# A first FFN chunk computed in the order in which x and the weights land, with the S5 preparation at other steps

### Which function is being tuned?

```python
def _rmsnorm(x, g):
    y = x * lax.rsqrt(jnp.mean(x * x, axis=-1, keepdims=True) + EPS) * g

def _ffn_half(x, g, w_gu, w_down):
    h = _rmsnorm(x, g)
    gate, up = jnp.split(h @ w_gu, 2, axis=-1)
    return (jax.nn.silu(gate) * up) @ w_down

for i in range(DEPTH):                       # DEPTH = 2
    x = x + 0.5 * _ffn_half(x, norm_g[i, 0], ffn_w_gate_up[i, 0], ffn_w_down[i, 0])
    h = _rmsnorm(x, norm_g[i, 1])
    m = _s5_mixer(h, ...) if i == 0 else _conv_mixer(h, ...)   # diagonal SSM, then gated convolution
    x = x + m
    x = x + 0.5 * _ffn_half(x, norm_g[i, 2], ffn_w_gate_up[i, 1], ffn_w_down[i, 1])
y = _rmsnorm(x, final_norm_g)
```

### What does the change do?

The first chunk of part 0 takes its (j, n) units in the order of `FIRSTSEQ`, with the sums of squares of n = 1 and 2 between them; GpSimd asks for weight pieces 1 to 4 after parts of x and not after all of it. The angle tables and the powers come at later steps (powers from step 22, not 16). The squares of part 1 come at steps 59 and 71, not 71 and 83, and its normalisation is spread over steps 79 to 94. At steps 59 and 71 VectorE does its part of the preparation ahead of the down groups, where at the last step of other chunks it does it after twelve of them.

```diff
-ANGS = [2, 5, 8, 11, 14]
+ANGS = [5, 8, 14, 18, 20]
+ANGD = {4: 3, 6: 4, 9: 5, 13: 6, 14: 7, 16: 8, 17: 9, 19: 10}
+REST = [12, 15, 18, 21]
+POW0 = 22
+FIRST = (0, 0, 0)
+FIRSTSEQ = [(None, 0), (0, 0), (None, 1), (1, 0), (0, 1), (None, 2), (1, 1), (2, 0), (2, 1), (0, 2), (1, 2), (2, 2),
+            (3, 0), (3, 1), (3, 2)]
+FIRSTUNIT = [e for e in FIRSTSEQ if e[0] is not None]
...
-            adds(0, 1, m, self.piece[("dn", 0, 5 if m < 5 else 6, 0, 0)])
+            adds(0, 1, m, self.piece[("dn", 0, 4 if m < 5 else 5, 0, 0)])
...
         for p in range(n):
-            if p == 0:
-                for i in range(2):
-                    G.wait_ge(self.ld_xa[i], 16)
-            if p == 1:
-                for i in range(2, 12):
-                    G.wait_ge(self.ld_xa[i], 16)
+            for i in (range(0, 2), range(2, 4), range(4, 6), range(6, 8), range(8, 12))[p] if p < 5 else ():
+                G.wait_ge(self.ld_xa[i], 16)
...
-        for n in range(3):
-            self.pe_start(n)
...
+    def pe_ffn_first(self):
+        f, c, h = FIRST
+        for j, n in FIRSTSEQ:
+            if j is None:
+                self.pe_start(n)
+                continue
+            P = self.piece[("gu", f, c, h, j)]
+            if n == 0:
+                self.wait_piece(P)
+            wv = self.wbf[P % NWBF][:, :].rearrange("p (h k c) -> p h k c", h=2, k=KT)
+            self.pe_acc(self.g[("gate", f, c, h, j, n)], wv[:, 0], h, n, j == 0)
+            self.pe_acc(self.g[("up", f, c, h, j, n)], wv[:, 1], h, n)
...
+            if (f, c, h) == FIRST and i == 1:
+                self.act_start(2)
+            if (f, c, h) == FIRST and i == 2:
+                self.act_start_rstd(2)
...
-        if s in (71, 83):
-            for m in (range(5) if s == 71 else range(5, KT)):
+        if s in (59, 71):
+            for m in (range(5) if s == 59 else range(5, KT)):
                 A.wait_ge(self.ld_xb[m], 16)
                 self.act_square(0, 1, m)
-        self.act_norm(0, 1, s - 82)
+        self.act_norm(0, 1, s - 73)
...
-                if not (kind in ("s5", "prep") and j * 3 + n == 11):
-                    self.dve_slot(kind, arg, s)
+            late = kind == "s5" or (kind == "prep" and s not in (59, 71))
+            if not (late and i == 11):
+                self.dve_slot(kind, arg, s)
+            if (f, c, h) == FIRST and i == 2:
+                self.dve_start(2)
...
-            if i == 12 and kind in ("s5", "prep"):
+            if i == 12 and late:
                 self.dve_slot(kind, arg, s)
...
-        if s < 12 and s % 3 < 2:
-            self.dve_angles(3 + s // 3 * 2 + s % 3)
-        elif 12 <= s < 16:
-            self.dve_consts_rest(s - 12)
-        if 80 <= s < 85:
-            self.dve_consts_s0(s - 80)
-        if 88 <= s < 94:
-            self.dve_norm(0, 1, range(4 * (s - 88), 4 * (s - 87)))
+        if s in ANGD:
+            self.dve_angles(ANGD[s])
+        if s in REST:
+            self.dve_consts_rest(REST.index(s))
+        if 79 <= s < 86:
+            self.dve_norm(0, 1, range(s - 79, s - 78))
+        elif 86 <= s < 95:
+            self.dve_norm(0, 1, range(7 + 2 * (s - 86), min(24, 9 + 2 * (s - 86))))
+        if 91 <= s < 96:
+            self.dve_consts_s0(s - 91)
```

More of the change, by code:

```diff
@@ L301, in ffn @@
                 piece(("gu", f, c, h, j), base + j)
-                for n in range(3):
[L303 to L306, removed]
+            for j, n in FIRSTSEQ if (f, c, h) == FIRST else [(j, n) for j in range(4) for n in range(3)]:
+                if j is None:
+                    group(("norm", 0, 0, n), self.a_ln, n + 1)
+                    continue
+                u = self.tu[("hid", f, c, h, j, n)] = len(self.tu)
+                group(("gate", f, c, h, j, n), self.a_t, u + 1)
+                group(("up", f, c, h, j, n), self.d_t, u + 1)
+                if n == 2:
+                    ends(("gu", f, c, h, j))
             for i in range(2):
@@ L357, in conv @@
                 adds(5, h, m, self.piece[("zo", h, m // 2)] + 1)
-        for n in range(3):
-            group(("norm", 0, 0, n), self.a_ln, n + 1)
         for h in range(NH):
@@ L412, in _number @@
                     bgroup(("pt", it - 1, i), self.a_mb, 4 * (it - 1) + i + 1)
+            if it == 3:
+                norm(0, 1)
             if it < 4:
@@ L415, in _number @@
                     bgroup(("pk", it, i), self.d_rp, 2 + 2 * it + i + 1)
-        norm(0, 1)
         norm(1, 0)
@@ L798, in pe_ffn @@
         T = self.nc.tensor
-        start = (f, c, h) == (0, 0, 0)
-        if c == 0 and not start:
+        start = (f, c, h) == FIRST
+        if start:
+            self.pe_ffn_first()
+        elif c == 0:
             self.wait_norm((0, 2, 3, 5)[f], h)
-        for j in range(4):
+        for j in range(4 if not start else 0):
             P = self.piece[("gu", f, c, h, j)]
@@ L806, in pe_ffn @@
             for n in range(3):
-                self.pe_acc(self.g[("gate", f, c, h, j, n)], wv[:, 0], h, n, start and j == 0)
+                self.pe_acc(self.g[("gate", f, c, h, j, n)], wv[:, 0], h, n)
                 self.pe_acc(self.g[("up", f, c, h, j, n)], wv[:, 1], h, n)
@@ L830, in pe_prep @@
     def pe_prep(self, s):
-        self.pe_norm(0, 1, s - 82)
-        it, k = divmod(s - 16, 16)
+        self.pe_norm(0, 1, s - 73)
+        it, k = divmod(s - POW0, 16)
         if it < 0:
@@ L978, in act @@
         A.activation(T["mag8"][:], T["lr"][:], AF.Exp, scale=8.0).then_inc(self.a_c, 1)
-        for n in range(3):
+        for n in range(2):
             self.act_start(n)
[L981 to L985, removed]
+            self.act_start_rstd(n)
         for h in range(NH):
@@ L1019, in act_start, with act_start_rstd @@
                          self.x[:, 0, 2 * i:2 * i + 2, n0:n0 + nsz], AF.Square).then_inc(self.a_sqs, 1)
+    def act_start_rstd(self, n):
+        A = self.nc.scalar
+        n0, nsz = PC[n]
         A.wait_ge(self.pe_grp, self.done("norm", 0, 0, n))
@@ L1115, in act_ffn @@
         A = self.nc.scalar
[L1116 to L1123, removed]
+        for i, (j, n) in enumerate(FIRSTUNIT if (f, c, h) == FIRST else [(j, n) for j in range(4) for n in range(3)]):
+            nsz = PC[n][1]
+            u = self.tu[("hid", f, c, h, j, n)]
+            A.wait_ge(self.pe_grp, self.done("gate", f, c, h, j, n))
+            self.act_tmp(u)
+            A.activation(self.tmp[u % 4][:, 0:nsz], self.bank(self.g[("gate", f, c, h, j, n)])[:, 0:nsz],
+                         AF.Silu).then_inc(self.a_t, 1)
+            self.act_slot(*self.slot_of(f, c, h, i))
+            if (f, c, h) == FIRST and i == 1:
+                self.act_start(2)
+            if (f, c, h) == FIRST and i == 2:
+                self.act_start_rstd(2)
         if (f, c, h) == LAST:
@@ L1134, in act_prep @@
         A = self.nc.scalar
-        if s in (71, 83):
-            for m in (range(5) if s == 71 else range(5, KT)):
+        if s in (59, 71):
+            for m in (range(5) if s == 59 else range(5, KT)):
                 A.wait_ge(self.ld_xb[m], 16)
                 self.act_square(0, 1, m)
-        self.act_norm(0, 1, s - 82)
+        self.act_norm(0, 1, s - 73)
+        if s == ANGS[0]:
+            T = self.s5s
+            A.wait_ge(self.d_c, 5)
+            A.activation(T["sn"][:], T["u"][:], AF.Sin).then_inc(self.a_c, 1)
+            A.activation(T["au"][:], T["u"][:], AF.Abs).then_inc(self.a_c, 1)
+            A.wait_ge(self.a_c, 5)
+            A.activation(T["cs"][:], T["au"][:], AF.Sin, bias=self.halfpi[:], scale=-1.0).then_inc(self.a_c, 1)
         if s in ANGS:
@@ L1263, in dve @@
         self.dve_start(1)
-        self.dve_start(2)
         for h in range(NH):
@@ L1364, in dve_ffn @@
             V.wait_ge(self.pe_grp, self.done("down", pf, pc, ph, 7, 2))
[L1365 to L1372, removed]
-                if not (kind in ("s5", "prep") and j * 3 + n == 11):
-                    self.dve_slot(kind, arg, s)
+        for i, (j, n) in enumerate(FIRSTUNIT if (f, c, h) == FIRST else [(j, n) for j in range(4) for n in range(3)]):
+            n0, nsz = PC[n]
+            u = self.tu[("hid", f, c, h, j, n)]
+            V.wait_ge(self.a_t, u + 1)
+            V.wait_ge(self.pe_grp, self.done("up", f, c, h, j, n))
+            V.tensor_tensor(self.hid[:, j, n0:n0 + nsz], self.bank(self.g[("up", f, c, h, j, n)])[:, 0:nsz],
+                            self.tmp[u % 4][:, 0:nsz], ALU.mult).then_inc(self.d_t, 1)
+            kind, arg, s = self.slot_of(f, c, h, i)
+            late = kind == "s5" or (kind == "prep" and s not in (59, 71))
[3 more added lines that the diff above has]
+                self.dve_start(2)
         for i, (m, n) in enumerate(self.downs(f, c, h)):
             n0, nsz = PC[n]
-            if i == 12 and kind in ("s5", "prep"):
+            if i == 12 and late:
                 self.dve_slot(kind, arg, s)
```

### What does the profiler show before the change?

How to read it: one execution, slowest core, us unless ns; L and a number is a source line. 1 busy time by engine, 2 the same in 40 slices (tenths; PEclk the granted TensorE clock), 3 DMA queues, 4 the chain that set the end, 5 groups by cost and what they waited for, 6 DMA issues and landing times.

```text
span 3311.9 us, 62729 instructions; the slowest of 8 cores (3309.7 to 3311.9 us)
## 1 busy us (share of the span) xinstructions
PE 3273.2 (99%) x21644; PEld 2079.7 (63%) x21644; DVE 1865.7 (56%) x4077; ACT 724.1 (22%) x1358; POOL 451.2 (14%) x529
## 2 busy tenths in 40 slices
PE   8999999999999999999999999999999999999997
PEld 6666666666666666666666666666666666666665
DVE  7777677756677666443454445344757444444345
ACT  4222313223222323111211112111221211121113
POOL 0001300002200022000200011000221200020001
PEclk9999999999999999999999999999999999999999
DMA  8765688774677643444444444444344444445443
GB/s 184 147 107 83 119 146 134 125 115 71 117 132 121 107 81 60 77 85 71 69 73 75 67 70 77 72 75 72 64 77 73 71 74 74 68 95 104 74 74 80
DMA packets 197024, 302.90 MB, mean 91 GB/s; under 512 B 97520, under 2 KB 134000, under 8 KB 196720
## 3 DMA queue, kind: packets, MB, share of 16 engines
q0 software_dynamic: 62640, 227.08, 43.5%
q1 hardware_dynamic: 132448, 69.58, 8.4%
q10 hardware_dynamic: 1632, 2.23, 0.3%
HBM read 497.92 MB, written 30.06 MB: 159 GB/s over the span
## 4 chain that ended last, share of the span: by engine, by line
PE 94%; DVE 2%; POOL 1%; DMA 1%; issue 1%; ACT 1%; SPq 0%; DVEq 0%; ACTq 0%; POOLq 0%
PE ps L785 63%; PE ps L824 27%; PE ps L959 2%; DVE sb_xn L1340 1%; POOL sb_rstd L688 1%; DMA sb_x<-xT 1%; PE ps L914 0%; PE ps L910 0%; DVE sb_x L1327 0%; PE ps L892 0%; PE ps L774 0%; SPq L640 0%; DMA w_ys<-sb_U 0%; DVE sb_hid L1370 0%; DVE sb_x L1382 0%
## 5 line engine op out<-in xcount | busy, mean ns | idle before, releaser
L785 PE MATMUL ps<-sb_xn,sb_wbf 128*128 128x408 bf16 (+1 forms) x14208 | 2209.5, 317 | 1.0 <-DVE sb_ze L1586 0.5
L785 PEld LDWEIGHTS ps<-sb_xn,sb_wbf 128*128 128x128 bf16 x14208 | 1383.4, 98 | 790.8 <-issue 3.2
L1370 DVE TENSOR_TENSOR sb_hid<-ps,sb_tmp 128x408 bf16<-128x408 f32 (+1 forms) x768 | 409.6, 535 | 1147.8 <-PE ps L785 1015.7
L824 PE MATMUL ps<-sb_hid,sb_wbf 128*128 128x408 bf16 (+1 forms) x6144 | 958.3, 317 | 8.6 <-DVE sb_hid L1370 5.6
L1382 DVE SCALAR_TENSOR_TENSOR sb_x<-ps,sb_x 128x408 f32<-128x408 f32 (+1 forms) x1536 | 765.2, 532 | 139.4 <-PE ps L824 87.1
L1121 ACT ACTIVATE sb_tmp<-ps 128x408 f32<-128x408 f32 (+1 forms) x768 | 359.9, 473 | 2126.9 <-PE ps L785 2118.3
L824 PEld LDWEIGHTS ps<-sb_hid,sb_wbf 128*128 128x128 bf16 x6144 | 600.2, 98 | 355.8 <-issue 16.4
L659 POOL DMA_DIRECT2D sb_wbf<-wpc x432 | 232.5, 540 | 2753.1 <-PE ps L785 1901.5
L688 POOL TENSOR_TENSOR sb_rstd<-sb_rstd,sb_sq 128x1088 f32<-128x1088 f32 x72 | 180.0, 2500 | 50.7 <-ACT sb_sq L1040 44.1
L1340 DVE SCALAR_TENSOR_TENSOR sb_xn<-sb_x,sb_small,sb_rstd 128x408 bf16<-128x408 f32 (+1 forms) x264 | 143.7, 590 | 0.0
L1040 ACT ACTIVATE sb_sq<-sb_x 128x1088 f32<-128x1088 f32 x84 | 92.7, 1108 | 97.6 <-POOL sb_rstd L688 54.5
(11 more groups left out here) (175 smaller groups left out, 900.5 us busy)
## 6 DMA issues: line engine op xcount, KB each, us to landing
sb_wbf<-wpc POOLq DMA_DIRECT2D x432, 512.0 KB, 7.1
sb_cs<-w_cs SPq DMA_DIRECT2D x20, 408.0 KB, 6.3
sb_x<-xT SPq DMA_DIRECT2D x8, 544.0 KB, 16.4
w_xs<-sb_xn SPq DMA_DIRECT2D x16, 272.0 KB, 6.8
sb_U<-w_xs SPq DMA_DIRECT2D x128, 34.0 KB, 4.4
sb_xn<-w_ys SPq DMA_DIRECT2D x128, 34.0 KB, 6.3
yT<-sb_x SPq DMA_DIRECT2D x8, 544.0 KB, 8.9
sb_mc<-w_mc SPq DMA_DIRECT2D x20, 216.0 KB, 5.8
```

Of the source, the lines that this page charges most:

```text
L785: mm = T.matmul(self.bank(g)[:, 0:nsz], w[:, k, :], self.xn[:, h, k, n0:n0 + nsz], start=(k == 0), stop=(k == KT - 1))
L824: mm = T.matmul(self.bank(g)[:, 0:nsz], wv[kk // 2][:, kk % 2, m * 128:(m + 1) * 128], self.hid[:, kk, n0:n0 + nsz], start=(kk == 0), stop ...
L1370: V.tensor_tensor(self.hid[:, j, n0:n0 + nsz], self.bank(self.g[("up", f, c, h, j, n)])[:, 0:nsz], self.tmp[u % 4][:, 0:nsz], ALU.mult).th ...
```

### How long did it take before?

| | |
|---|---|
| median of 3 runs | 3312.99 us (3312.92 to 3313.39) |
| the profiled execution | 3312.92 us, span of its slowest core 3311.9 us |
| TensorE busy | 3273.2 us, 99% of the span |
| VectorE busy | 1865.7 us, 56% |
| ScalarE busy | 724.1 us, 22% |
| GpSimd busy | 451.2 us, 14% |
| share of TensorE in the chain that ended last | 94% |

### What was predicted before the run?

The prediction took TensorE, busy for 99% of the span, to bound the kernel. 3313.0 us plus 1.5 for the start and 0.5 for weight piece 5, less 4.4 for the collision, gave 3310.6 us, range 3305.5 to 3315.0.

### Faster or slower?

New time over old: 1.0027, so close to no change.

The changed kernel takes 3322.4 us, the kernel before on the same chip 3313.2 us: a ratio of 1.0027, 95% interval 1.0018 to 1.0037, so 9.1 us slower. Predicted were 3310.6 us, within 3305.5 to 3315.0. All times from here on are medians of the undisturbed runs, where the cores of both dies had the same clock.

A forecast was written before the change was run, and what follows sets the result against it.

The forecast's parts named there:

- Moving this step of VectorE ahead of the down groups keeps it clear of GpSimd's adds: about 4.4 us less: At 296 us: a VectorE multiply slowed to 2.56 us, TensorE's 2.58 us wait and slow matmuls go; about 4.4 us less.
- my strongest way to the slower side: Earlier weight requests delay x, piece 5 lands late, GpSimd's adds hit another step, the stall stays: about 3316.5 us; no own chance.
- The rest of the moved preparation runs beside a busy TensorE and costs nothing: Preparation steps other than the VectorE step moved ahead of the down groups: hidden beside busy TensorE, 0 us in the sum.
- the sum: Whole kernel: 3313.0 + 1.5 + 0.5 - 4.4 = 3310.6 us; the 4.4 covers a wait and 18 matmuls taking 4.67, not 2.8.
- the early start: First gate and up: first unit begins at about 24 us, not 29.8, yet they end near 61.5, 1.5 us later than before.
- the sums of squares between the units: Start: sums for n = 1 and n = 2, formerly filling waiting time, go between units and take 3.4 and 2.4 us.
- the wait for the second xn: Start: unit (0, 1) waits for VectorE's eight xn, 4.5 us after a new rstd, partly hidden; about 3 us lost.
- The terms that I gave (27, 3.4, 2.8, 3, 2.8, 2.4 and 22): Start: first unit's end, n = 1 sum, a unit, xn wait, a unit, n = 2 sum, nine units left; said to end near 61.5.
- The first unit: Start of gate and up: begins at about 24 us when its weight piece lands, takes 2.8 us, ends near 27.
- The late request for weight piece 5: Start: piece 5 is asked for only after (0, 2), which may cost another 0.5 us.

### Why was the prediction wrong?

**The main cause.** The changed kernel is 9.1 us slower because TensorE waits twice between 288 and 336 us, 3.09 and 2.54 us, and runs matmuls behind these waits at half clock (granted clock 0.50): behind the first on seven of the eight cores, behind the second on two. With both waits taken out of the changed kernel it took 3314.2 us where the kernel before took 3314.0; with only the first taken out 3318.9, with only the second 3319.0. The balance: the two waits and the slow matmuls behind them cost 8.8 us. The kernel before had one such wait, of 2.58 us, and was 3.4 us faster without it. So the waits make 5.4 of the 9.1 us, and 3.7 us are lost at the other new steps, of which more below.

**"Moving this step of VectorE ahead of the down groups keeps it clear of GpSimd's adds: about 4.4 us less" was the step that failed.** The price of a collision was near, the direction was not. The kernel before with just this step moved behind the adds took 3310.6 us against 3314.0, 3.4 us less (the interval just reaches no change; in the trace the stretch around it became 4.4 us shorter on the slowest core and 2.7 on most). But the change moved it to the other side, where GpSimd arrives at once: at step 71 the squares are now those of tiles 5 to 7, whose first can be added alone, where tiles 0 and 1 both had to be squared before the first add. GpSimd began at 289.02 us, the VectorE step ran from 288.4, and two of its instructions took 2.67 and 2.57 us in place of 0.28. At step 59, where two squares still come first, the same move did keep VectorE clear: its step ended just as the first add began, at 244.77 us. The collision at step 71 was also dearer than the old one: it met two whole adds and VectorE was late by about 4.7 us, where before it met the rest of one add and one whole one (1.42 and 2.56 us, late by about 3.4); TensorE waited 3.09 us and not 2.58. A stall that stays was part of my strongest way to the slower side, at 3316.5 us, and I gave it too little chance. Yet with this wait alone left in, the changed kernel took 3319.0 us, and 3322 needed the second wait.

**"The rest of the moved preparation runs beside a busy TensorE and costs nothing" failed too.** TensorE itself has parts in the preparation and stands in their order. The norm of part 1, moved from step 86 to 77, holds ScalarE for 6.2 us with its two table loads of 1.28 us. It now stands in front of a chain of VectorE's power step 78, ScalarE's copy of its result at 79 and TensorE's product with it at 80, which stood at step 74 before. TensorE waited 2.54 us for that copy. With TensorE's products of this quarter two steps later the wait was gone, and the kernel was 5.1 us slower than the one before in place of 9.1. The Trainium skill's page "ScalarE: Activation LUTs" (section "What ACT_TABLE_LOAD costs") gives about 1283 ns for the load, as this trace shows, and 1380 ns more for a drain; here the load starts 0.01 us behind the instruction before it and the next one 0.02 us behind the load (324.57 to 324.58, 325.86 to 325.88 us), so that drain isn't seen.

**The clock was counted for the gain and left out of the risk.** The slow matmuls were in the sum as 1.9 us for one wait. On the slowest core after, the stretch with the two waits took 56.5 us; the same kernel without them takes 45.8. Of these 10.7 us, 5.6 are waiting. The core with the same two waits whose clock stayed up took 52.0, so 4.5 us are slow matmuls, most of them the 2.9 that the 72 matmuls behind the first wait took longer and the 1.6 of the 32 behind the second. The last 0.6 is in part a product that the kernel without the waits makes one chunk later. So each us of waiting cost 1.8 on the slowest core.

**The start was right in kind, and its terms partly off.** I expected the early start to be spent by the sums of squares between the units and by the wait for the second xn, with the first gate and up ending at 61.5 us, 1.5 later. The terms that I gave (27, 3.4, 2.8, 3, 2.8, 2.4 and 22) add up to 63.4 and not to 61.5, a slip of 1.9 us. It began at 23.8 us (24 predicted) and ended at 60.3. The first unit took 4.9 us and not 2.8, for a reason that stays open: the granted clock reads 1.00 there. The two sums took 2.05 and 1.30 us and not 3.4 and 2.4, the waits for the second xn came to five times 0.22 us and not 3, and the last nine units took 21.4 us and not 22. The down groups began at 60.2 us on average of the cores, 0.5 earlier than before, with a new wait of 0.67 us behind them. The 0.5 is no more than cores and executions differ: with both waits away they began at 61.1 on average with the new start and with the old one. With the start alone undone the kernel took 3323.3 us, and with both waits away it made no difference either (3313.9 and 3314.2). The late request for weight piece 5, priced at 0.5 us, cost nothing on the slowest core, where no down group waited for a weight piece.

**What is left.** Without its two waits the changed kernel should beat the one before, which keeps its own collision; it only draws level. Without its waits and with the old start it took 3313.9 us, the kernel before without its collision 3310.6. So it loses 3.3 us more at the new steps (3.7 with the new start). The profiles of these two kernels show more waiting in the first: 1.48 us for hid in chunk 1, where the angle table of step 20 now holds ScalarE and the constants of step 21 hold VectorE, 0.6 us for hid in chunk 7, 0.2 us for a copy and 0.7 us for a sum of squares, some 2.9 in all. No run took these waits away, so that their share is read and not tested. The other 0.4 us has no wait of its own in the profile and stays open.

### What carries over to other kernels?

Side work put beside a busy engine is free only while no engine of the main chain meets it: look, for every moved step, at what GpSimd is doing in the same 3 us and at what ScalarE does in the two steps before. If a two-input VectorE instruction must share a stretch with GpSimd adds, put it behind the last of them and not in front of the first, whose start moves with the order of the tiles (here it came 0.7 us sooner behind the last product into hid at step 71 than at step 59). A wait of TensorE has to be priced with the slow matmuls behind it: the two waits of 2.5 and 3.1 us here cost 1.8 times their length on the slowest core.

### What did the runs show of the hardware?

- A VectorE instruction of 0.28 us with both inputs in SBUF that meets a GpSimd add lasts until the add ends: 2.67 and 2.57 us beside two adds of 5.19 us together, and 1.42 us in the kernel before, where it came in the middle of an add. Between two adds a single one slipped through in 0.28 us, so that a step of six met two of them.
- The same wait doesn't cost the same on every core. Behind the first wait of about 3.1 us core 0 kept a granted clock of 1.00 and its 72 matmuls took 11.22 us; core 1 took 12.90 and core 7 14.14. Behind the wait of 2.54 us two of eight cores ran slowly in the changed kernel, and six of eight in the kernel with the first wait away. The kernel before showed this on three of its eight cores (50.0 us from chunk 5 to 6, against 48.3). As the slowest core sets the time, a wait has to be priced by the unluckiest of eight.
